# Sample steps as two half chains, four branch buffers, own-token sums moved into the state stage, and a last rotation in three parts

### Which function is being tuned?

```python
def s5_mixer(u, h0_re, h0_im, ...):
    xr = einsum('ntgc,gpc->ntgp', ug, bbr)          # xi alike
    _, _, hr, hi = lax.associative_scan(combine, (a_r, a_i, xr, xi), axis=1)
    y = einsum('ntgp,gcp->ntgc', hr, c_re) - einsum('ntgp,gcp->ntgc', hi, c_im)
    y = gelu(y + d_skip * uf)
    z = y @ w_glu
    return z[..., :D] * sigmoid(z[..., D:]), hr[:, -1], hi[:, -1]

def dilated_sample(q, kv_new, kv_past, window, dil):   # per branch, 4 new tokens
    idx = wp + arange(t)[:, None] - dil * arange(m + 1)[None, :]
    kg = concatenate([kv_past, kv_new], 1)[:, clip(idx, 0)]
    sc = einsum('ntgre,ntjge->ntgrj', qh, kg[:, :, :, 0]) * HEAD_DIM ** -0.5
    lse = logsumexp(where(valid, sc, -inf)); p = exp(sc - lse)
    return einsum('ntgrj,ntjge->ntgre', p, kg[:, :, :, 1]), lse

# then over the three branches, for the prompt and for the samples:
o = einsum('gnth,gnthe->nthe', softmax(stack(lses), 0), stack(outs)) @ w_o
```

### Which lines change?

1. State stage. The own-token sums of blocks 3 to 6 are made between the first 9 and the last 9 turned units, copied by ScalarE to on-chip memory and added by VectorE to the state's sums later; in the loop over the blocks only block 7 still has its own-token matmuls. ScalarE issues half of the DMAs that build T. The spread of the carries takes 32 instructions of up to 960 elements in place of 56 of 480, and begins after the last turned unit.
2. End of the prompt's attention. The last rotation is cut into three parts in three steps; the zeros of the samples' query tile come by DMA from a constant in place of three GpSimd memsets; the queries are placed in 4 steps in place of 8.
3. Sample stage. The maximum and the exponential of step u+1 are done in step u, so that P of step u is turned before the scores of step u+1; the last step's PV goes to a bank of its own; the pieces go through four buffers in place of two and lie otherwise over the steps; some loads are issued in another order.

```diff
-        self.crot = at("CROT", [128, 2, NSEG - 1, 2, NQ // 2], F32, CRI_AT)
         self.ct = at("CT", [128, 2, 2, NQ], F32, WT_AT)
-        self.c0 = at("C0", [128, NSEG - 1, 2, NQ // 2], F32, WT_AT)
-        self.c1 = at("C1", [128, NSEG - 1, 2, NQ // 2], F32, PW_AT)
+        self.cc = [at(f"C{i}", [128, NSEG - 1, SEG // 2, NQ // 2], F32, RAW_AT + 8192 + 4096 * i) for i in range(2)]
...
+    OWN_KEPT = range(3, KT - 1)
...
-                for r in range(2):
-                    sp.dma_start(tv[GC * t:GC * t + GC, :, x, r, GC * t:128],
-                                 s.ksb[32 * x + 16 * r:32 * x + 16 * r + 16, :, 0:128 - GC * t]).then_inc(f.k_out, 16)
+                sp.dma_start(tv[GC * t:GC * t + GC, :, x, 0, GC * t:128],
+                             s.ksb[32 * x:32 * x + 16, :, 0:128 - GC * t]).then_inc(f.k_out, 16)
...
-        sp.wait_ge(f.s_state, 1)
+        sp.wait_ge(f.scanned, 2)
...
+        act.wait_ge(f.t_zero, 1)
+        act.wait_ge(f.k_kept, 4)
+        tv = s.t[:].rearrange("p (m x r) n -> p m x r n", x=4, r=2)
+        for t in range(L):
+            for x in range(4):
+                act.dma_start(tv[GC * t:GC * t + GC, :, x, 1, GC * t:128],
+                              s.ksb[32 * x + 16:32 * x + 32, :, 0:128 - GC * t]).then_inc(f.k_out, 16)
...
             if u == UNITS // 2:
+                for k in OWN_KEPT:
+                    act.wait_ge(f.own_done, k - OWN_KEPT[0] + 1)
+                    for r in range(2):
+                        nc.scalar.activation(y_view(k, r), ps[:, 2 * (k % 3) + r, :].rearrange("p (x t c) -> p x t c", x=4, c=GC),
+                                             ACT.Copy).then_inc(f.own_kept, 1)
                 act.wait_ge(f.local, 1)
...
-        act.wait_ge(f.k_out, 1024)
...
-            if k == 3:
+            if k == 6:
                 ahead.hi(act, 1)
             if k < KT:
-                act.wait_ge(f.y_done, k + 1)
                 for r in range(2):
-                    nc.scalar.activation(s.y1[:, k].rearrange("p t (x r c) -> p r x t c", r=2, c=GC)[:, r],
-                                         ps[:, 2 * (k % 3) + r, :].rearrange("p (x t c) -> p x t c", x=4, c=GC),
-                                         ACT.Gelu_apprx_tanh).then_inc(f.gelu, 1)
+                    if k in OWN_KEPT:
+                        act.wait_ge(f.summed, 2 * (k - OWN_KEPT[0]) + r + 1)
+                        src = y_view(k, r)
+                    else:
+                        act.wait_ge(f.y_done, k + 1)
+                        src = ps[:, 2 * (k % 3) + r, :].rearrange("p (x t c) -> p x t c", x=4, c=GC)
+                    nc.scalar.activation(y_view(k, r), src, ACT.Gelu_apprx_tanh).then_inc(f.gelu, 1)
...
-            if k == 3 or k == 5:
-                ahead.lo(dve, k // 5)
+            if k == 3 or k == 6:
+                ahead.lo(dve, k // 6)
...
+        def sum_own(k):
+
+            dve.wait_ge(f.y_done, k + 1)
+            for r in range(2):
+                v = ps[:, 2 * (k % 3) + r, :].rearrange("p (x t c) -> p x t c", x=4, c=GC)
+                nc.vector.tensor_tensor(y_view(k, r), v, y_view(k, r), ALU.add).then_inc(f.summed, 1)
 
         dve.wait_ge(f.carried, 1)
-        dve.wait_ge(f.k_done, 4)
+        dve.wait_ge(f.k_out, 1024)
+        dve.wait_ge(f.h_turned, UNITS)
         for half in range(2):
             qs = slice(NQ // 2 * half, NQ // 2 * half + NQ // 2)
-            c, cr = s.states(0)[:, 1:NSEG, 0, :, qs], s.crot[:, half]
-            nc.vector.tensor_scalar(cr[:, :, 0], c[:, :, 1], -1.0, None, ALU.mult)
-            step(nc.vector.tensor_copy(cr[:, :, 1], c[:, :, 0]))
-            for i in range(SEG - 1):
...
-                step(nc.vector.tensor_tensor(s.c1[:], cr, pi, ALU.mult))
-                step(nc.vector.tensor_tensor(x, x, s.c0[:], ALU.add))
-                ins = nc.vector.tensor_tensor(x, x, s.c1[:], ALU.add)
-                if i < SEG - 2:
-                    step(ins)
-                else:
-                    ins.then_inc(f.scanned, 1)
...
+            for part, (lo, n) in enumerate(((0, SEG // 2), (SEG // 2, SEG // 2 - 1))):
+                c0, c1 = (s.cc[j][:, :, 0:n] for j in range(2))
+                carry = [bc(s.states(0)[:, 1:NSEG, 0, j, qs], 2, n) for j in range(2)]
+                pw = [bc(s.pt[:, j, lo:lo + n, qs], 1, NSEG - 1) for j in range(2)]
+                for j, op in enumerate((ALU.subtract, ALU.add)):
+                    x = after[:, 1:NSEG, lo:lo + n, j, qs]
+                    nc.vector.tensor_tensor(c0, carry[0], pw[j], ALU.mult)
+                    step(nc.vector.tensor_tensor(c1, carry[1], pw[1 - j], ALU.mult))
+                    step(nc.vector.tensor_tensor(x, x, c0, ALU.add))
+                    ins = nc.vector.tensor_tensor(x, x, c1, op)
+                    if part and j:
+                        ins.then_inc(f.scanned, 1)
+                        dve.wait_ge(f.scanned, half + 1)
...
+            if k + 1 in OWN_KEPT:
+                sum_own(k + 1)
             low(k)
...
-            if k >= 3:
-                pe.wait_ge(f.gelu, 2 * k - 4)
+            if k in OWN_KEPT:
+                if k - 3 in OWN_KEPT:
+                    pe.wait_ge(f.own_kept, 2 * (k - 3 - OWN_KEPT[0]) + 2)
+            elif k > 3:
+                pe.wait_ge(f.summed, 2 * (k - 3 - OWN_KEPT[0]) + 2)
             for j in range(8):
                 g = 8 * k + j
-                nc.tensor.matmul(ps[:, 2 * (k % 3) + j % 2, 128 * (j // 2):128 * (j // 2) + 128], s.u2_of(g, 0, NCH), s.t[:, g, :],
-                                 start=(j < 2), stop=False)
-
-        for u in range(UNITS):
+                mm = nc.tensor.matmul(ps[:, 2 * (k % 3) + j % 2, 128 * (j // 2):128 * (j // 2) + 128], s.u2_of(g, 0, NCH), s.t[:, g, :],
+                                      start=(j < 2), stop=(k in OWN_KEPT and j >= 6))
+            return mm
+
+        for u in range(UNITS // 2):
             turn_x(u)
         pe.wait_ge(f.k_out, 1024)
+        pe.wait_ge(f.h_kept, UNITS // 2)
+        pe.wait_ge(f.k_kept, 4)
         for k in range(KT):
             for r in range(2):
                 for x in range(4):
                     g = 8 * k + 2 * x + r
                     nc.tensor.matmul(sample_out(k, x, r, 32), s.u2_of(g, NCH + NS, 32), s.t[:, g, 0:64], start=(k == 0), stop=False)
+        for k in OWN_KEPT:
+            take_u(k).then_inc(f.own_done, 1)
+        pe.wait_ge(f.own_kept, 2 * len(OWN_KEPT))
+        for u in range(UNITS // 2, UNITS):
+            turn_x(u)
         for k in range(KT):
             for i in range(2):
...
-        pe.wait_ge(f.k_kept, 4)
...
+            if k in OWN_KEPT:
+                if k - 3 in OWN_KEPT:
+                    pe.wait_ge(f.summed, 2 * (k - 3 - OWN_KEPT[0]) + 2)
+                else:
+                    pe.wait_ge(f.gelu, 2 * k - 4)
...
+                                              s.w[half, q, i].rearrange("p t c -> p (t c)"),
+                                              start=(k in OWN_KEPT and x == 0 and i == 0), stop=(x == 3 and i == 1))
...
-                if k + 2 < KT:
-                    take_u(k + 2)
+                if k + 1 < KT and k + 1 not in OWN_KEPT and k + 1 > 2:
+                    take_u(k + 1)
...
+        elif p < 4:
+            pool.wait_ge(self.pv_sample, 1)
         else:
-            pool.wait_ge(self.taken, 2 * p - 2)
-            pool.wait_ge(self.mixed, self.adds(p - 2))
-        pool.dma_start(s.ob[:, p % 2], s.od[w // 2, b][:, w % 2].rearrange("p t q -> p (t q)")).then_inc(self.b_in[p % 2], 16)
+            last = max(q for q in range(p) if RING[q] == RING[p])
+            pool.wait_ge(self.taken, 2 * last + 2)
+            pool.wait_ge(self.mixed, self.adds(last))
+        pool.dma_start(s.obs[RING[p]], s.od[w // 2, b][:, w % 2].rearrange("p t q -> p (t q)")).then_inc(self.b_in[RING[p]], 16)
...
-    def zero_queries(self, b):
-        self.nc.gpsimd.memset(self.s.qbl[:, b], 0.0).then_inc(self.qb_zero, 1)
+    def zero_queries(self, pool, b, zero):
+        pool.dma_start(self.s.qbl[:, b], zero.to_broadcast([128, 2 * NSMP * 32])).then_inc(self.qb_zero, 16)
...
-            if u == 85:
+            if u == 84:
                 pool.wait_ge(prj, N_GR * N_IT)
+                keys_s.zero_queries(pool, 0, a["c_zero"])
+            if u == 87:
                 pool.wait_ge(roped, 3 * N_GR)
-            if 85 <= u < 88:
-                keys_s.zero_queries(u - 85)
+                for part in range(1, 3):
...
+        def turn_by(c, part):
+
+            qa, qb = s.qa[:, c % 2], s.qb(c)
+            if part == 0:
+                dve.wait_ge(swapped[c % 2], swaps(c))
+                nc.vector.tensor_tensor(qa[:], qa[:], s.rope[:, 0], ALU.mult).then_inc(turned_by, 1)
+            elif part == 1:
+                nc.vector.tensor_tensor(qb[:], qb[:], s.rope[:, 1], ALU.mult).then_inc(rotated, 1)
+            else:
+                dve.wait_ge(turned_by, 1)
+                dve.wait_ge(rotated, c + 1)
+                b = c // 3 % 3
```

(190 more changed lines are left out.)

10 lines of the change are left out of this document (7 added, 3 removed).

### Where does the old version spend its time?

The page is one execution under the profiler, slowest core; times in us unless marked ns, Lnnn a source line. Parts: engine busy times, 40 slices in busy tenths (PEclk is TensorE's granted clock), DMA queues, the critical chain, the costliest instruction groups (busy, mean ns, idle before and its releaser), DMA issues.

```text
span 2845.1 us, 44442 instructions
## 1 busy us (share of the span) xinstructions
PE 2688.5 (94%) x18634; PEld 2556.7 (90%) x18634; DVE 1368.4 (48%) x2284; ACT 833.0 (29%) x1682; POOL 269.7 (9%) x435
## 2 busy tenths in 40 slices
PE   5589999999999999999999999888999999999998
PEld 4488999999999999988888888756999999999998
DVE  8972135423332333766667766666254333233325
ACT  7221122111111112335555455443131111111212
POOL 2300000000000000012133424330000000000000
PEclk8689999999999999999999999998999999999999
DMA  3411111111111111322334546466111111111101
GB/s 97 80 36 47 53 37 47 41 46 58 44 43 45 44 44 39 107 69 78 81 78 123 131 114 141 156 216 254 45 45 45 45 44 44 44 44 44 44 30 62
DMA packets 174496, 205.28 MB, mean 72 GB/s; under 512 B 47335, under 2 KB 129687, under 8 KB 174089
## 3 DMA queue, kind: packets, MB, share of 16 engines
q1 hardware_dynamic: 154512, 159.29, 18.5%
q0 software_dynamic: 19840, 44.00, 5.9%
HBM read 156.73 MB, written 27.82 MB: 65 GB/s over the span
## 4 chain that ended last, share of the span: by engine, by line
PE 76%; DVE 8%; ACT 3%; issue 2%; DMA 1%; POOL 1%; SPq 0%; DVEq 0%; ACTq 0%; POOLq 0%
PE PS L221 12%; PE PS L218 11%; PE PS L217 11%; PE PS L396 8%; PE PS L400 8%; PE PS L397 8%; PE PS L2190 4%; PE PS L2191 4%; PE PS L2192 4%; PE PS L2205 2%; PE PS L2232 2%; PE PS L2219 1%; DVE SSB L2121 1%; DVE SQ L191 1%; DVE TMP L328 1%
## 5 line engine op out<-in xcount | busy, mean ns | idle before, releaser
L217 PE MATMUL PS<-XH,WH 128*128 128x352 f32 x1920 | 617.7, 322 | 3.7 <-PEq L103 3.7
L218 PE MATMUL PS<-XL,WH 128*128 128x352 f32 x1920 | 619.0, 323 | 0.0
L396 PE MATMUL PS<-HIDH,WH 128*128 128x352 f32 x1536 | 494.9, 323 | 8.1 <-DVE HIDL L331 8.1
L397 PE MATMUL PS<-HIDL,WH 128*128 128x352 f32 x1536 | 494.6, 323 | 0.0
L221 PE MATMUL PS<-XH,WL 128*128 128x352 f32 x1920 | 414.9, 324 | 0.0
L217 PEld LDWEIGHTS PS<-XH,WH 128*128 128x128 f32 x1920 | 362.4, 189 | 4.2 <-issue 4.1
L218 PEld LDWEIGHTS PS<-XL,WH 128*128 128x128 f32 x1920 | 361.2, 188 | 0.1
L347 DVE TENSOR_TENSOR H<-PS,H 128x1056 f32<-128x1056 f32 x128 | 160.9, 1257 | 391.5 <-PE PS L400 391.1
L400 PE MATMUL PS<-HIDH,WL 128*128 128x352 f32 x1536 | 331.6, 324 | 0.0
L221 PEld LDWEIGHTS PS<-XH,WL 128*128 128x128 f32 x1920 | 329.4, 188 | 0.0
L396 PEld LDWEIGHTS PS<-HIDH,WH 128*128 128x128 f32 x1536 | 289.3, 188 | 12.7 <-DVE HIDL L331 12.7
(11 more groups left out here) (382 smaller groups left out, 3412.2 us busy)
## 6 DMA issues: line engine op xcount, KB each, us to landing
RAW<-w_up SPq DMA_DIRECT2D x32, 1024.0 KB, 5.4
RAW<-w_down SPq DMA_DIRECT2D x32, 1024.0 KB, 4.9
KVR<-cache_kv_w SPq DMA_DIRECT2D x18, 1024.0 KB, 10.5
QB<-QA SPq DMA_DIRECT2D x120, 132.0 KB, 2.5
ARAW<-w_q SPq DMA_DIRECT2D x24, 512.0 KB, 4.8
O_SCRATCH<-OT POOLq DMA_DIRECT2D x96, 128.0 KB, 2.8
OB<-O_SCRATCH POOLq DMA_DIRECT2D x24, 512.0 KB, 6.8
RAW<-w_glu SPq DMA_DIRECT2D x16, 512.0 KB, 4.7
```

Source lines behind the costliest of these rows:

```text
L217: nc.tensor.matmul(out, wh(k), xh[:, k, c], start=(k == 0), stop=False)
L218: nc.tensor.matmul(out, wh(k), xl[:, k, c], start=False, stop=False)
L396: nc.tensor.matmul(out, w, m.hidh[:, k, q], start=(k == 0), stop=False)
L397: nc.tensor.matmul(out, w, m.hidl[:, k, q], start=False, stop=False)
```

### How long did it take before?

| what | us |
|---|---|
| median of 3 runs | 2842.31 (2840.43 to 2843.61) |
| the profiled execution, its own time | 2846.91 |
| its span in the profile | 2845.1 |
| TensorE busy with matmuls | 2688.5 (94%) |
| VectorE busy | 1368.4 (48%) |
| ScalarE busy | 833.0 (29%) |
| GpSimd busy | 269.7 (9%) |

### Did it help?

New time over old: 0.9963, so close to no change.

| | before | after |
|---|---|---|
| median, 9 runs each | 2843.61 us | 2831.77 us |
| the profiled execution, its own time | 2846.91 us | 2831.03 us |
| its span | 2845.1 us | 2829.2 us |
| TensorE busy | 2688.5 us (94%) | 2676.9 us (95%) |

The ratio is 0.9963 with a 95% interval of 0.9952 to 0.9974: 10.5 us faster. The two profiled executions lie 15.9 us apart, so not all that differs between their traces belongs to the change.

A forecast was written before the change was run, and what follows sets the result against it. TensorE was taken as not full in two stretches, busy 50.02 of 58.00 us in the block loop and 79.06 of 99.00 in the sample stage. Gains of 6 + 8 + 2 = 16 us gave 2826 us, range 2813 to 2840.

The forecast's parts named there:

- this third term: End of the attention: the rotation in three parts gives about 2 us.
- Sample stage, forecast 8 us: Sample stage: turning P ahead of the next scores, the buffers and the separate bank gain 8 us, four tenths of TensorE's idle time.
- The rival I named: State and sample stages: ScalarE's DMA issues, half-clock own-token sums and zeros by DMA give about 2850 us; slower by over 0.2%: 0.07.
- The rival's first step: State stage: ScalarE's 32 DMA issues hold back its copies of the turned units; no size or chance of its own.
- State stage, forecast 6 us: State stage: four own-token sums, 7.8 us at full clock, leave the loop and fit mostly into TensorE's 15.43 us gap; gain 6 us.
- a small loss: State stage: spread of the carries starts some 3 us later, its half takes some 16 us; first state sums start about as before.

### Why was the prediction right in its range, and where its steps missed?

The forecast was 2826 us (2813 to 2840) as the sum of three gains, 6 + 8 + 2 = 16 us. The kernel took 2831.77 us, 10.5 us less than before by the ratio. Direction and range held, but all three terms were mis-sized: by the traces the state stage gave about 4 us instead of 6, the sample stage 2 to 3 instead of 8, and the end of the attention about 4 instead of 2, by something else than the rotation that the 2 us stood for. That this third term came out larger and covered a part of what the others lacked was luck.

The main cause, outright: the change gains in all three places, by some 4 us in the state stage, 4 us at the end of the attention and 8 us in the last five sample steps, and it gives 6 us back at once in the first two sample steps. There VectorE waits 6.1 us for the attention's statistics and 6.2 us for the third mask. Counted from the first sample score, it asks for the mask 3.0 us sooner than before, the mask lands 4.7 us later, and the kernel before had 1.5 us to spare. With the mask issued ahead of the statistics' loads and the maxima over the branches moved to the end of the next step, the same kernel took 2821.85 us (0.9926, 0.991 to 0.9943), and its sample stage 85.5 us instead of 93.4. Before the change that stage took 96.5 us. What each of the two moves is worth alone wasn't measured.

**Sample stage, forecast 8 us.** The step that failed is that four tenths of TensorE's idle 19.9 us would go; it idled 19.8 us after. The reason I gave, P turned ahead of the next scores, worked where it could: TensorE's waits for the turned P fell from 2.8 to 0.3 us, the last five distances between PV groups fell by 1.8, 2.2, 1.4, 1.3 and 1.4 us, and the tail from the last PV group to the output product by 1.3 us. But its waits for the kept output, which I expected to shorten, rose from 4.7 to 14.2 us, as VectorE stood waiting for the two transfers before it copied that output. I took only the waits that the kernel before had, and didn't ask which transfers the new order needs sooner. The mask of 240 KB stood behind three 1 MB cache loads and took 15.4 us to land. The first two distances grew by 6.2 us, and 3.1 us was left. With this part alone the time was 0.9996 (0.9986 to 1.0006) of before.

**The rival I named.** I priced a slower kernel by the zeros written by DMA holding back the loads of the sample stage. With the zeros by memset again, the sample stage took 95.2 us, not less, and the mask's wait was 8.2 us. The loads were late by their place in the order and not for the 3 MB of zeros. What did fill the DMA engines while the mask waited was 3 MB of cache loads issued by the sync engine and 2 MB of pieces issued by GpSimd: they were 0.98 busy at 350 GB/s for 15.4 us, which is 5.4 MB. The Trainium skill, "DMA: Bandwidth & Descriptors", "Issuing engines are not separate DMA queues", has it that the queues of all engines run on the same 16 DMA engines; the trace agrees, since the loads of both queues and the mask make about these 5.4 MB together. The rival's first step, ScalarE's DMA issues holding back its copies of the turned units, did come true: it issued from 102.5 to 124.0 us, copied none meanwhile, and TensorE waited 20.0 us for it. It can have cost little: the units matter through VectorE, which waited 2.4 us for the last of them.

**End of the attention, forecast 2 us for the rotation in three parts.** It shortened by 4.3 us, from 50.9 to 46.6 us, but not by the rotation alone: with only the memsets put back it took 50.8 us. In the kernel before, two of three GpSimd memsets of about 2 us held VectorE's small scaling of the maxima, for 1.9 and 2.1 us where its median is 0.17, and ScalarE and TensorE waited behind it. That is 3.7 us over the median together. I had read past those rows of before, where the instruction's own duration told it; these are GpSimd and VectorE at one of the places:

```profile
1852.04 2.07 POOL L1829 MEMSET QBL<- 128x2048 f32 x1
```

```profile
1852.01 2.13 DVE L2125 TENSOR_SCALAR ML<-MX 128x4 f32<-128x4 f32 x1
```

The Trainium skill, "SBUF — State Buffer", "Who interferes with whom", says that a VectorE copy or tensor_scalar in a two-port mode and a GpSimd instruction shut each other out for the whole instruction; the trace agrees, 2.81 us beside two memsets and 0.26 us at the same place without them, though no run shows which mode the instruction was in. With the end of the attention changed alone the timed gain was 2.3 us with an interval that holds zero (0.9992, 0.9983 to 1.0002), so the 4 us are known from traces alone.

**State stage, forecast 6 us.** Most of the timing came as said: ScalarE's half of the copies of T was issued by 124 us (forecast 123), the last unit was turned at 155 (154), the spread of the carries started 3.5 us later (3) and its half took 16.6 us (16). One part did not: the four own-token sums in the gap were to run at a lower clock, and ran at nearly the full one (7.66 us for 64 matmuls, granted clock 0.96). That the last unit still came near the forecast has another reason, perhaps the wait for ScalarE, which no run separates; so this hit was partly luck. The step that failed is the sum drawn from the parts, 7.8 us of own-token sums less a small loss. With this part alone the kernel gained 4.0 us (0.9986, 0.9975 to 0.9998), and the stage 3.8 us against two kernels that have it unchanged. From the traces: counted from the last K matmul, block 6 of the state's sums began at 109.7 us with the stage unchanged and at 102.6 us with it changed, 7.1 us sooner; then the changed kernel has block 7's own-token sum still to do, 1.95 us, which the other had done a block earlier, and a new wait of 1.55 us. That leaves 3.6 us. The new wait is VectorE's: its add of 1.3 us a block fits under TensorE's 4.9 us, as forecast, except where a cast of weights of 2.28 us stands in the same block. And of the five sums in the loop before, that of block 3 ran ahead of a wait of 2.35 us for VectorE, so taking it out only made room for waiting. That last point rests on the traces. With two sums kept ahead instead of four, block 3's sum moved behind the wait and the stage took 125.5 us, 2.3 of them by matmuls at half clock: that leans to it, but doesn't show it.

**A trap in the pair of traces.** They differ by 15.9 us, the medians by 11.8. The profiled execution of before had three groups of matmuls in its state stage at half clock that other executions of the same code had at full clock, worth 3.4 us, and the stretch of unchanged code between the gated product and the last projection varied from 1593.4 to 1597.4 us over eight kernels. The sample stage varies as much. With the code of before it took 96.5, 94.7 and 96.6 us in three kernels, with the new code in its first order 93.4, 91.5, 95.2 and 96.7 us in four, 1.7 us less in the mean; the 3.1 us of the pair are not to be taken to the tenth. The wait for the mask is in all four (6.2 to 8.2 us) and in none of the three, and the 85.5 us of the other order lie outside either group. The three parts timed alone add up to 7.4 us of the 10.5; whether the rest is noise or the parts help one another stays open.

### What carries over to other kernels?

When a step is moved ahead in a pipeline, list every transfer that it reads and move their issues ahead by as much: a 240 KB load behind 3 MB of others in its queue, and beside 2 MB from another queue, held VectorE for 6.2 us. Look also at what arrives with little to spare before the change: this mask landed 1.5 us ahead of its use. A gain at the start of a stage is only kept if the queue that feeds it starts earlier too. Look for single instructions whose longest duration is ten times their median: that names an interference which no list of waits shows. And take the worth of a stage from more than one trace, with part of the change alone, before a pair of traces is believed.

### What did the hardware show that was not expected?

- A GpSimd memset of 128x2048 elements (1.9 to 2.0 us) stretches a VectorE tensor_scalar of 128x4 from 0.17 to 1.6, 1.9, 2.1 and, under two memsets, 2.8 us, while the masked maximum from PSUM right before it keeps its 0.28 us. The same zeros by DMA cost GpSimd 0.7 us for an issue and VectorE nothing that the trace shows.
- After the same wait of 2.35 us in the same code TensorE's granted clock went down to 1.2 GHz in one execution (8 matmuls in 1.94 us, 16 in 3.62; 0.86 as the mean of the 25 us from 175) and stayed at 2.4 GHz in another (1.07 and 1.95 us; mean 1.00).
- What stands ahead of a small transfer counts for more than its size: the third mask of 240 KB took 15.4 us from issue to landing behind 3 MB of cache loads and 2.9 us when it was issued ahead of them. The eight masks took 11.7 us in the median and the cache loads of 1 MB 13.0, nearly the same.
